# A hybrid encoder layer on eight cores: weights as the stationary side in 128x128 blocks, 136 own rows moving, x transposed on the host

### Which function is being tuned?

```python
mod = jax.nn.silu(c) @ W['w_ada'] + W['b_ada']                 # (D, 6 D), one c per request group
sh1, sc1, g1, sh2, sc2, g2 = jnp.split(mod[:, None, :], 6, axis=-1)
h = rms_norm(x, W['g_norm1']) * (1 + sc1) + sh1
a_in, b_in, q, k, v, qi, ki, wi, gl = split_cols(h @ W['w_in'])   # 7752 columns
a = a_in[..., :D] * jax.nn.sigmoid(a_in[..., D:])
a = causal_dwconv(concat(hist, a), W['w_dw'], W['b_dw'])          # 31 taps
y_a = jax.nn.silu(layer_norm(a, ...)) @ W['w_pa']
u, v_ = split(gelu(b_in))
y_b = (u * spatial_gate(layer_norm(v_, ...), W['w_s'], W['b_s'], L)) @ W['w_pb']
# q, k rms-normed; an indexer (qi, ki, wi) picks the top 256 (48) keys; softmax attention over them
y_c = sparse_attention(q, k_all, v_all, qi, ki_all, wi, q_pos, topk, ...) @ W['w_pc']
m = gates[:, :, 0] * y_a + gates[:, :, 1] * y_b + gates[:, :, 2] * y_c
x = x + g1 * (m @ W['w_o'])
h2 = rms_norm(x, W['g_norm2']) * (1 + sc2) + sh2
x = x + g2 * (jnp.square(jax.nn.relu(h2 @ W['w_1'] + W['b_1'])) @ W['w_2'] + W['b_2'])
# also returned: k, v, ki, the last 30 conv inputs, the normalised v_ rows of the sample
```

### What was edited?

Every weight is packed on the host in 1 MB units of 256 columns, contiguous in each partition, and goes through a ring of seven places. In the products of the own rows a 128x128 block of the weight is now the stationary side, and the 128 own rows and the 8 own sample rows move together (136 columns, laid out by channel); GT and VL have 196 columns, with history and window rows in them. The results lie by channel, as the next product wants them. There is no fp32r split left but in the keys and values. V and w_ada keep the old form, in units of 256 columns. x comes transposed from the host: the key weights are multiplied by the gain of the first norm and split once, the raw transposed x is split, the rows' scale is applied when the result is evicted, and the shift is added as a row afterwards. The residual, the gates, both norms and the MLP work by channel; conv taps are given out 40 first and then 19 for each attention item. The output y is stored by channel and turned on the host.

```diff
-CB = 512
-RING = 3
+MV = P + OWN_S          # 136
+UNIT = 2 * KT * P       # 256 columns of a weight, 1 MB
+UC = 2 * P
+RING = 7
+NFF = FF // UC
+TAPS_FIRST, TAPS_ITEM = 40, 19
 
 def load(name):
+    i = AT[name]
+    if i >= RING:
+        sp.wait_ge(u_mm, i - RING + 1)
+    sp.dma_start(slot(name), weights[i]).then_inc(w_ld[i % RING], 16)
...
+sp.dma_start(par[:, :], par_in).then_inc(par_ld, 16)
+load_turned(0)
+sp.dma_start(flat(kvi[:, :, :]), kvi_w).then_inc(kvi_ld, 16)
+for name in FRONT[0:4]:
+    load(name)
+load_rows(0)
+load_turned(1)
...
-def strips_product(bank, first, stationary, w):
-    for k in range(KT):
-        for j in range(STRIPS):
-            last = nc.tensor.matmul(ps[strip(j), bank, first:first + P], stationary(k), w[:, k, P * j:P * (j + 1)],
-                                    start=(k == 0), stop=(k == KT - 1))
-def three_products(out, x, k, w_hi, w_lo, first, last):
-    nc.tensor.matmul(out, x_hi[:, k, :], w_hi, start=first, stop=False)
-    nc.tensor.matmul(out, x_lo[:, k, :], w_hi, start=False, stop=False)
-    return nc.tensor.matmul(out, x_hi[:, k, :], w_lo, start=False, stop=last)
+def chunk(name, c, x, n, steps=range(KT)):
+    w = by_chunk(name)
+    for k in steps:
+        last = nc.tensor.matmul(ps[:, BANK[name], n * c:n * (c + 1)], w[:, c, k, :], x(k), start=(k == 0), stop=(k == KT - 1))
+    return last
+
+def unit(name, x, n=MV):
+    landed(name)
+    bank_free(name)
+    chunk(name, 0, x, n)
+    chunk(name, 1, x, n).then_inc(u_mm, 1)
...
+def both_values(name):       # V
+    product(ps[:, BANK[name], 0:UC], lambda k: xc[:, k, X_OWN:X_MINE], lambda k: w[:, k, :])
+    for k in range(KT):
+        for h in range(2):
+            last = nc.tensor.matmul(ps[half(h), BANK[name], UC:UC + P], everyone(k), w[:, k, P * h:P * (h + 1)],
+                                    start=(k == 0), stop=(k == KT - 1))
...
+for j in range(12):
+    unit(f"GL{j}", mine)
+    if j - 1 in GATE_ADA:
+        fold(GATE_ADA[j - 1])
+    if j < 9:
+        attention(j + 3)
+    if j in GATE_ADA:
+        ada(GATE_ADA[j])
...
+# VectorE, each w_1 unit
+own.mark(nc.vector.tensor_tensor(b, src[:, :, MV:MV + 2], par[:, R_B1 + 2 * j:R_B1 + 2 * j + 2]..., ALU.add))
+nc.vector.tensor_tensor(t, src[:, :, 0:MV], rs2[:, :].unsqueeze(1).broadcast_to([P, 2, MV]), ALU.mult).then_inc(ev_d, 1)
+for c in range(2):
+    for g, on in enumerate((slice(0, P), slice(P, MV))):
+        ins = nc.vector.tensor_scalar(t[:, c, on], t[:, c, on], b[:, c, g:g + 1], 0.0, ALU.add, ALU.max)
+own.step(ins)
+nc.vector.tensor_tensor(f[:, j % 4, :, :], t, t, ALU.mult).then_inc(f_ok, 1)
```

More of the change, by code:

```diff
@@ L61 @@
 C_KI = C_QI + IH * IDIM
[L62 to L65, removed]
+C_GL = C_KI + IDIM + IH
+KW = NKV * DH
+V_AT = KW + IDIM + IH
+KVI = V_AT + KW
 R_ADA = 0
[L69 to L72, removed]
+R_GN1, R_GN2, R_BDW, R_LCG, R_LCB, R_CP, R_CS = (6 * KT + KT * i for i in range(7))
 R_GQ = R_CS + KT
[L74 to L93, removed]
@@ L107 @@
[L107 to L117, removed]
+R_B1 = R_GQ + 1
+R_B2 = R_B1 + FF // P
+R_N = R_B2 + KT
+T_DW, T_CC = 0, KT * CONV_W
+T_MIX = T_CC + KT * HIST
+T_WSO = T_MIX + OWN_S
+T_HIS = T_WSO + KT * OWN_S
+T_WIN = T_HIS + 1
+T_GK = T_WIN + HIST
+T_N = T_GK + DH
+UNIT = 2 * KT * P
+UC = 2 * P
+RING = 7
@@ new lines @@
+NFF = FF // UC
+FRONT = ["A4", "A5", "A6", "A7", "A0", "A1", "A2", "A3"]
+GATE_ADA = {1: "A16", 3: "A17", 5: "A18", 7: "A19", 9: "A20", 10: "A21"}
+STREAM = FRONT + ["QI0", "QI1", "Q0", "Q1", "Q2", "Q3"]
+for _j in range(4):
+    STREAM += [f"GT{_j}", f"VL{_j}", f"A{8 + _j}"]
+for _j in range(4):
+    STREAM += [f"V{_j}", f"A{12 + _j}"]
+STREAM += [f"U{_j}" for _j in range(4)]
+for _j in range(12):
+    STREAM += [f"GL{_j}"] + ([GATE_ADA[_j]] if _j in GATE_ADA else [])
+BRANCHES = ("PB", "PC", "PA")
@@ new lines, with evicted_by_vector, released_by_scalar @@
+STREAM += [f"{_b}{_j}" for _b in BRANCHES for _j in range(4)] + ["A22"] + [f"WO{_j}" for _j in range(4)] + ["A23"]
+STREAM += ["W1_0", "W1_1"]
+for _j in range(2, NFF):
+    STREAM += [f"W1_{_j}", f"W2_{_j - 2}"]
+STREAM += [f"W2_{NFF - 2}", f"W2_{NFF - 1}"]
+AT = {n: i for i, n in enumerate(STREAM)}
+ADA = [n for n in STREAM if n[0] == "A"]
+def evicted_by_vector(name):
+    return name[:2] in BRANCHES or name[:2] in ("WO", "W1")
+def released_by_scalar():
+    out, held = [], None
+    for n in STREAM[len(FRONT):]:
+        if n[0] == "A":
+            held = n
+        else:
+            out += [n] * (not evicted_by_vector(n) and n[:2] != "W2") + [held] * (held is not None)
+            held = None
+    return out
@@ L120, in slope @@
+EV_A = {n: i + 1 for i, n in enumerate(released_by_scalar())}
+EV_D = {n: i + 1 for i, n in enumerate(n for n in STREAM if evicted_by_vector(n))}
+TURN = [n for n in STREAM if n not in FRONT and n[:2] != "W2"]
+BANK = {n: i % 3 for i, n in enumerate(TURN)}
+BEFORE = {n: TURN[i - 3] for i, n in enumerate(TURN) if i >= 3}
+FOLDED = {n: i + 1 for i, n in enumerate(ADA)}
 def slope(h):
@@ L179, in build_program @@
[L179 to L188, removed]
+    weights, kvi_w = given("weights", (len(STREAM), P, UNIT)), given("kvi_w", (P, KT * KVI))
@@ new lines, in glu_rows, with everyone, keys @@
+            def glu_rows(k):
+                return xc[:, k, 0:X_ALL]
+            def everyone(k):
+                return xc[:, k, X_ALL:X_N]
+            pe.wait_ge(sel_ok, 1)
+            pe.wait_ge(c_ok, 1)
+            for i, name in enumerate(FRONT[0:4]):
+                ada_product(name, 6 + i % 2)
+                fold(name)
+            def keys(i):
+                pe.wait_ge(xk_lo, i + 1)
+                if i >= 2:
+                    pe.wait_ge(kv_ev, i - 1)
+                n_a = V_AT if i == 0 else V_AT - IH
+                bank = 2 * (i % 2)
+                for k in range(KT):
+                    if i == 0:
+                        pe.wait_ge(wkv_lo, k + 1)
+                    hi, lo = x_hi[i % 2][:, k, :], x_lo[i % 2][:, k, :]
+                    for part, (x, w) in enumerate(((hi, kvi_hi), (lo, kvi_hi), (hi, kvi_lo))):
+                        first, stop = k == 0 and part == 0, k == KT - 1 and part == 2
+                        nc.tensor.matmul(ps[:, bank, 0:n_a], x, w[:, k, 0:n_a], start=first, stop=stop)
+                        last = nc.tensor.matmul(ps[:, bank + 1, 0:KW], x, w[:, k, V_AT:KVI], start=first, stop=stop)
+                last.then_inc(kv_mm, 1)
@@ new lines, in _ @@
+            for i in range(3):
+                keys(i)
+            pe.wait_ge(xsq_ok, 1)
+            product(ps[:, 5, 0:X_N], lambda k: mean_d[:, :], lambda k: x_sq[:, k, :]).then_inc(nrm_mm, 1)
+            ada_product("A0", 6)
+            ada_product("A1", 7)
+            keys(3)
+            fold("A0")
+            fold("A1")
+            ada_product("A2", 6)
+            ada_product("A3", 7)
+            keys(4)
+            fold("A2")
+            fold("A3")
+            keys(5)
+            pe.wait_ge(shift_ok, 1)
@@ new lines, in _ @@
+            pe.wait_ge(nrm_rt, 1)
+            for bank, n, c in ((4, V_AT, 0), (5, KW, V_AT)):
+                for k in range(KT):
+                    last = nc.tensor.matmul(ps[strip(k % STRIPS), bank, 0:n], spad[:, k, :], kvi[:, k, c:c + n],
+                                            start=(k < STRIPS), stop=(k >= STRIPS))
+            last.then_inc(sw_mm, 1)
+            keys(6)
+            pe.wait_ge(sw_cp, 1)
+            nc.tensor.matmul(ps[:, 4, 0:V_AT], sel_p[:, :], sw_in[:, 0:V_AT], start=True, stop=True)
@@ L728, in _ @@
+            nc.tensor.matmul(ps[:, 5, 0:KW], sel_p[:, :], sw_in[:, V_AT:KVI], start=True, stop=True).then_inc(sw_bc, 1)
+            pe.wait_ge(h_ok, 1)
+            pe.wait_ge(ada_front, 8)
+            for k in range(KT):
+                for h, c in enumerate((0, V_AT)):
+                    nc.tensor.matmul(ps[half(h), 6, 0:KW], everyone(k), kvi[:, k, c:c + KW], start=(k == 0), stop=(k == KT - 1))
+            product(ps[0:DEC, 7, 0:IDIM], everyone, lambda k: kvi[:, k, KW:KW + IDIM])
             for k in range(KT):
@@ new lines, in _ @@
+            last.then_inc(s_mm, 1)
+            keys(7)
+            unit("QI0", mine)
+            unit("QI1", mine)
+            pe.wait_ge(ki_add, 1)
+            pe.wait_ge(sw_ok, 1)
+            for t in range(SLOTS):
+                last = flip(cols2(4)[:, P * t:P * (t + 1)], ki2[:, t, :, :].rearrange("p a c -> p (a c)"))
+            last.then_inc(ki_tr, 1)
+            pe.wait_ge(s_ev, 1)
+            flip(ps[:, 3, 0:DEC], ki2_s[0:DEC, :, :].rearrange("p a c -> p (a c)")).then_inc(ki_tr, 1)
@@ new lines, in _ @@
+            ada("A9")
+            pe.wait_ge(q_rs, 1)
+            pe.wait_ge(hot_ok, 1)
+            pe.wait_ge(ixs_relu, 2)
+            for h in range(H):
+                last = nc.tensor.matmul(third(h), onehot[0:H, h, :], rq[0:H, :], start=True, stop=True)
+            last.then_inc(qbc_mm, 1)
+            unit("GT2", glu_rows, GLU_N)
+            fold("A9")
```

(116 more changed lines are left out.)

2149 lines of the change are left out of this document (774 added, 1375 removed).

### What did one profiled run look like?

One profiled execution on the slowest core, in us unless ns is written; L12 is line 12 of the kernel. 1 busy time (PEld: TensorE's weight loads), 2 busy tenths in 40 slices (PEclk: granted clock), 3 DMA queues, 4 the chain that ended last, 5 costly groups with the idle time before them and its releaser, 6 DMA issues.

```text
span 632.9 us, 11914 instructions; the slowest of 8 cores (610.6 to 632.9 us)
## 1 busy us (share of the span) xinstructions
PE 558.5 (88%) x5035; PEld 406.6 (64%) x5035; DVE 414.9 (66%) x864; ACT 268.4 (42%) x452; POOL 51.7 (8%) x89
## 2 busy tenths in 40 slices
PE   0185599997999999999999999989888999999996
PEld 0152399974445556464666678776664888888874
DVE  2433153205699999897987785788783768666665
ACT  2642622222421112334355454794655444545522
POOL 0002203002000103000001112201200000000000
PEclk9997599997999999999999999999998888888888
DMA  6979503039353389996477567387974767776630
GB/s 201 307 245 272 176 1 100 1 90 305 133 204 136 134 271 299 316 332 214 150 250 253 178 198 251 114 260 267 247 242 158 205 234 279 283 274 230 208 121 36
DMA packets 59426, 129.34 MB, mean 204 GB/s; under 512 B 3316, under 2 KB 6980, under 8 KB 59373
## 3 DMA queue, kind: packets, MB, share of 16 engines
q1 hardware_dynamic: 54589, 114.32, 54.5%
q0 software_dynamic: 4496, 14.06, 6.8%
q10 hardware_dynamic: 288, 0.20, 0.2%
HBM read 127.06 MB, written 1.51 MB: 203 GB/s over the span
## 4 chain that ended last, share of the span: by engine, by line
PE 72%; DMA 20%; DVE 2%; ACT 2%; POOL 2%; issue 2%; SPq 1%; ACTq 0%
PE ps L613 14%; PE ps L752 8%; PE ps L628 8%; PE ps L788 6%; PE ps L790 6%; PE ps L789 6%; PE ps L609 5%; DMA ring<-w_in 4%; PE ps L620 3%; DMA ring<-w 3%; DMA w_row<-w_ada 3%; DMA x<-x_keys 3%; PE ps L1119 3%; PE ps L941 2%; PE ps L672 2%; DMA ring<-w_o 2%
## 5 line engine op out<-in xcount | busy, mean ns | idle before, releaser
L1257 ACT ACTIVATE hi<-ring 128x1024 fp32r<-128x1024 f32 x108 | 111.7, 1056 | 80.1 <-PE ps L790 80.1
L1779 DVE TENSOR_TENSOR ring_lo<-ring,hi 128x1024 fp32r<-128x1024 f32 x108 | 127.2, 1219 | 15.3 <-ACT hi L1257 12.6
L613 PE MATMUL ps<-ring,h_own 128*128 128x512 f32 x192 | 85.1, 597 | 0.0
L1760 DVE SCALAR_TENSOR_TENSOR conv<-apad,wdwT,conv 128x166 f32<-128x166 f32 x240 | 73.7, 382 | 0.0
L613 PEld LDWEIGHTS ps<-ring,h_own 128*128 128x128 f32 x192 | 35.7, 190 | 44.7 <-issue 44.7
L1717 DVE TENSOR_SCALAR_CACHE_REDUCE rel<-score,cand 128x1024 f32<-128x1024 f32 x31 | 39.6, 1279 | 1.1
L788 PE MATMUL ps<-hi,t_hi 128*128 128x512 f32 x88 | 38.0, 431 | 1.5 <-DVE ring_lo L1779 1.5
L790 PE MATMUL ps<-ring_lo,t_hi 128*128 128x512 f32 x88 | 36.8, 418 | 0.0
L789 PE MATMUL ps<-hi,t_lo 128*128 128x512 f32 x88 | 36.7, 417 | 0.0
L628 PE MATMUL ps<-ring,h_e 128*32 128x128 f32 x960 | 31.0, 284 | 5.4 <-DMA ring<-w_in 5.4
L628 PEld LDWEIGHTS ps<-ring,h_e 128*32 128x32 f32 x960 | 26.5, 114 | 10.9 <-DMA ring<-w_in 6.8
(11 more groups left out here) (424 smaller groups left out, 1030.3 us busy)
## 6 DMA issues: line engine op xcount, KB each, us to landing
ring<-w_in SPq DMA_DIRECT2D x17, 2048.0 KB, 12.0
ring<-w SPq DMA_DIRECT2D x16, 2048.0 KB, 9.6
ring<-w_ada SPq DMA_DIRECT2D x8, 2048.0 KB, 12.4
w_row<-w_ada POOLq DMA_DIRECT2D x16, 512.0 KB, 7.1
x<-x_keys SPq DMA_DIRECT2D x4, 1024.0 KB, 15.0
ring<-w_pb SPq DMA_DIRECT2D x2, 2048.0 KB, 9.8
ring<-w_pa SPq DMA_DIRECT2D x2, 2048.0 KB, 8.7
ring<-w_pc SPq DMA_DIRECT2D x2, 2048.0 KB, 9.6
```

The costliest lines, as they stand in the source:

```text
L613: last = nc.tensor.matmul(out, stationary(k), weights(k), start=(k == 0), stop=(k == n - 1))
L1257: nc.scalar.activation(hi[piece][:, :], ring[:, i % RING, PIECE * piece:PIECE * (piece + 1)], ACT.Copy).then_inc(hi_ok, 1)
L1760: ins = nc.vector.scalar_tensor_tensor(conv[:, k, :], line, tap, conv[:, k, :], ALU.mult, ALU.add)
L1779: nc.vector.tensor_tensor(ring_lo[:, at, on], ring[:, at, on], hi[piece][:, :].bitcast(F32), ALU.subtract).then_inc(lo_ok, 1)
```

### How fast was the old version?

| | |
|---|---|
| median of 3 runs | 634.04 us (632.76 to 634.8) |
| profiled execution, its own time | 634.94 us |
| span of the profiled core (slowest of 8: 610.6 to 632.9) | 632.9 us |
| PE busy | 558.5 us (88%) |
| PE weight loads busy | 406.6 us (64%) |
| DVE busy | 414.9 us (66%) |
| ACT busy | 268.4 us (42%) |
| POOL busy | 51.7 us (8%) |
| DMA | 129.34 MB, mean 204 GB/s |

### Did it help?

Faster: a run takes 11.7% less time than it did.

The changed kernel took 555.76 us (median of 10 runs, 554.0 to 558.54) against 633.49 us for the kernel before on the same chips (624.0 to 635.51); the ratio is 0.8826, 95% interval 0.8784 to 0.8867. The prediction was 555 us. An execution in which the cores of one die were granted a lower TensorE clock takes longer (612.1 us in one of the twelve of the changed kernel, with four cores at 0.85 to 0.88) and is left out of the medians unless the text says so.

What follows compares the result with a forecast made beforehand. The prediction took TensorE to bound the kernel from about 79 us to the end. Front 28, projections 18, MLP 20, transposes 27 off, new waits 14 on: 634 - 28 - 18 - 20 - 27 + 14 = 555 us, range 528 to 592.

Steps and rivals of the forecast that it cites:

- The form of the products: Projections and MLP: a float32 weight block with 136 rows moving takes 0.24 us, its weight load hidden behind the columns.
- the 18 forecast: Projections: four blocks at 0.96 us against 1.14 us before in float32, giving about 18 us.
- the 20 us forecast there for the form: MLP: four blocks at 0.96 us against 0.78 plus about 0.28 us at clock 0.81, giving about 20 us.
- The earlier keys: Front: keys' products start near 40 us instead of 79.1, about 10 us of sample products move behind, some 28 us gained.
- Projections, branches, MLP, transposes: After the keys: projections give about 18 us, MLP about 20, branches nothing, transposes with their waits 25 to 30.
- New waits of VectorE: Attention: VectorE's taps, 19 per attention item, beside evictions, may cost 10 to 15 us of new waits.
- The stream of weights: Weight loads: 1 MB per 3.84 us wants 273 GB/s, below the 332 of the best slices, though not by much.
- The way to the other side: Whole stream: dense float32 blocks bring the clock to about 0.8, costing 80 us more, 638 us; chance of slower 0.04.

### Why was the prediction right?

The forecast was 555 us, the measured time 555.8. The sum held by stages, though several of its terms were off and cancelled; that the total came within 1 us is luck. Of the 78.5 us between the slowest cores of the two profiled executions, 26.4 us are the earlier keys and 52.1 us the later stages, and some 12 of the 52 are one core's clock.

The main cause of the measured outcome is that TensorE, which bounds the kernel, starts on its main work earlier, waits less and has less to do: 26 us by keys that begin earlier, 21 us of idle time that is gone in the branches (7.6 to 0) and in the MLP (17 to 3), 13 us of transposes (6 in the projections, 7 in the MLP) and some 10 us of cheaper block products in the projections. New waits of 7 us in the projections count against them. The runs show the first part to go through to the end, and that plain float32 products of the old form would cost more in the MLP; no run put the split or the transposes back, so the other parts are read from the two traces. The steps:

**The form of the products.** A block is a 128x128 piece of a weight. The prediction said that a 128x128 float32 block with 136 rows moving costs 0.24 us, as loading a new weight block hides behind that many columns, and that the gain over streaming each weight twice (own rows, then sample rows in strips) is about 38 us in projections and MLP. A block took 0.232 us (3.71 us for 16). Against plain float32 with the activations as the stationary side this is a gain. In the projections, where the kernel before used that form for all but a quarter of the units, it was some 10 us against the 18 forecast: about 168 us of block products before (85.1 + 7.9 for own rows, 31.0 + 22.0 for strips, and an estimated 21.8 for 96 split products at 0.227) and 158 us after (86.7 + 47.0, and 15.1 + 9.4 for V). With only the MLP put into that form, all loads unchanged, the kernel took 582.8 us instead of 555.8; a pair of units took 9.31 us instead of 7.48. But in the MLP the kernel before had three split products, and the 20 us forecast there for the form were too many. They were priced at the granted clock of 0.81 of one core, and even by its own prices, 0.78 + 0.28 us against 0.96 for four blocks, the 128 groups of four give 13 us. At full clock, on core 3, a block cost 0.231 us before and 0.232 us after: the form by itself gained nothing there. Two records make one float32 product, and two rows of the changed kernel's timeline show how near the limit 136 columns are, since both products load a new 128x128 block:

```profile
348.55 0.47 PE L890 MATMUL ps<-wmT,v_a 128*128 128x128 f32 x2
348.86 0.29 PE L891 MATMUL ps<-wm_o,v_b 128*128 128x8 f32 x2
349.00 0.47 PE L890 MATMUL ps<-wmT,v_a 128*128 128x128 f32 x2
```

The pair repeats every 0.45 us, though the second product moves only 8 columns; 128 columns alone pace at 0.224 us (16 records on the chain in 1.79 us), so the 8 columns cost about 0.22 us too, the time of their weight loads. Had the 8 sample rows been a product of their own on the same block, a block would have cost about 0.45 us by these rows; moving them together with the 128 own rows is what makes the form pay. The Trainium skill says in "TensorE: Matmul & The Clock Gate", section "LDWEIGHTS (loading the stationary operand)", that a load takes, in ns, the number of its columns divided by 1.2, which is 107 ns for 128; the trace agrees with about 112 ns for a record, a quarter of the 0.45 us.

**The earlier keys.** The prediction had the keys' products begin near 40 us instead of 79.1, with 10 us of small products moved behind them, 28 us in all. Measured: they began at 31.3 us (-47.8), and the keys' stage grew from 55.6 to 77.0 us (+21.4), 26.4 us in all. Both terms were sized too low (39 and 10 us), and the errors cancelled. Not only the sample's products but also four w_ada units, the norm's sums and the shift row moved in among the keys. That a front's gain lasts to the end was assumed and then shown: with the first tile of x loaded later, the keys began 22.2 us later and the kernel took 576.8 us, 21.0 us more.

**Projections, branches, MLP, transposes.** The prediction had -18 us for projections, -20 for the MLP, 25 to 30 for transposes and their waits, and +14 for new waits, together -51. Measured for the three stages from the end of the keys: -12.1, -7.8 and -32.2, together -52.1. Core 3 of the same execution as the slowest core before had a granted clock of 0.97 to 1.00 in the MLP and spent 146 us there instead of 158: about 12 of the 32 us are the clock of one core, and 20 are the change's. Of these, 14 are idle time (TensorE was busy 128.9 of 146 us there, and 122.3 of 125.6 after; 7.4 us of the 17 were waits for w_2) and 7 are transposes. The split products of before (146 us) were quicker than the plain float32 of the run with the old form put back (153.7 us), and slower than the new form (125.6 us), in which TensorE is never idle between 450 and 550 us. In the branches TensorE was busy for 67.9 us before and for 67.7 after: the form gave nothing, as forecast, and nearly all of the 7.8 us were waits. In the projections it was busy for 18.9 us less (10 of them block products, 6 transposes) and idle for 6.9 us more.

**New waits of VectorE.** The prediction put 10 to 15 us on the conv taps between the attention items. The size was about right, the cause was not. With half of the taps left out, four cores at a clock of 0.98 took 546.7 us on average instead of 551.8, 5 us less. The larger wait is an earlier one. PE's waits in the changed kernel, and VectorE's and GpSimd's timelines around the longest that isn't a load:

```profile
PE ps L637 <- DMA ring<-weights: 17.7, 1, 17.7
PE ps L777 <- DVE rq L1368: 7.4, 1, 7.4
PE ps L637 <- DVE modc L1252: 3.1, 1, 3.1
```

```profile
164.26 3.60 POOL L520 TENSOR_TENSOR ktok<-ktok,kss 128x2048 f32<-128x2048 f32 x1 [43.36 <-DVE kss L1365]
167.94 4.61 POOL L521 TENSOR_TENSOR ktok<-ktok,tabs 128x2048 f32<-128x2048 f32 x1
```

```profile
165.65 2.24 DVE L1361 TENSOR_SCALAR back<-cnt 128x2 int32<-128x2 f32 x1
...
168.12 1.28 DVE L1341 TENSOR_SCALAR_CACHE_REDUCE rel<-score,cand 128x1024 f32<-128x1024 f32 x1
...
169.77 2.80 DVE L1361 TENSOR_SCALAR back<-cnt 128x2 int32<-128x2 f32 x1
...
178.71 0.99 DVE L1368 RECIPROCAL rq<-rq 8x136 f32<-8x136 f32 x1
```

TensorE waits 7.4 us for the queries' inverse norms, a 1 us reciprocal that stands in the middle of VectorE's top-k search. The search is held up twice on the way: an operation on 128x2 elements that takes 0.2 us elsewhere takes 2.24 and 2.80 us, and ends each time within 0.05 us of a large GpSimd multiplication (167.86 and 172.55 us). After the wait the granted clock is 0.50 from 180 to 184 us (1.2 GHz, the lower of its two levels), and a GT unit takes 8.07 us instead of 5.41. The Trainium skill says in "SBUF — State Buffer", section "SBUF: two separate sides", that VectorE and GpSimd share a port pair by an exclusive lock held for a whole instruction, which on VectorE's side only operations in a two-port mode or with two SBUF inputs take. These rows agree: the small operations waited to the end of the multiplication, while the counting operation between them ran at its usual 1.28 us; in which mode the small one ran they don't show. No run took this wait away, so its worth for the whole kernel (7.4 us and some 5 us at half clock) is read from the trace and not shown.

**The stream of weights.** The prediction only said that 273 GB/s are below what the best slices reach. In the changed kernel TensorE waited for a weight unit only once, for 17.7 us at the start. But the deep ring has a part in that which the prediction left out: with four places instead of seven the kernel took 578.8 us, and all of that was lost before the attention's products, none in the MLP. When two small tables no longer stood in the weights' queue it took 572.4 us, in one execution on another chip; the cores' means were 7 to 9 us lower. Pieces of 2 KB instead of 8 KB rows gave 558.9 us, which is not clear of noise. Why the waits for loads of the kernel before are gone from the MLP (7.4 us on core 3) is not shown: its ring, its 2 MB blocks and the split that held a place all changed at once.

**The way to the other side.** It was a granted clock of about 0.8 under dense 128x128 blocks, 638 us. It did not come: the MLP ran at 1.00, and the cores' mean clocks were 0.978 to 0.988. Nor did the rows it was drawn from show a clock that such products bring about: in that execution, with the same products, the cores 4 and 5 had 0.82 from 480 to 600 us and the other six 0.97 to 1.00.

### What carries over to other kernels?

If a weight block is used for two small groups of rows, make the weight the stationary side and move both groups in one product: with 128 + 8 rows the block cost 0.232 us, while a separate product for 8 rows costs nearly as much as 128. This pays against plain float32 in the other form; three split products with 512 columns moving cost the same per block at full clock, and there the gain is in the split and the transposes that fall away. Price a plan with rows of a core that ran at full clock. Price a plan by stages and add the start: what the first dependent product waits for goes through to the end one to one. Keep small loads that others wait for out of a queue whose head may wait for a free ring place.

### What did the runs show that was not expected?

- At full clock the three split products of the MLP with their strips cost as much per block as the new form (0.231 and 0.232 us).
- Four ring places instead of seven cost 23.0 us, though the stream's densest stage (1 MB in 3.7 us) lost nothing with four: it was 125.6 us long in both.
- The first tile of x behind 8.8 MB of other loads delayed the keys by 22.2 us and not by 10, and ScalarE's program order had its first operation on that tile ahead of a copy that TensorE waited for (31.2 us).
- An operation on 128x2 elements took up to 2.8 us instead of 0.2 us beside a GpSimd multiplication of 128x2048.
